# Gate and up products of block 1 as two 64-row halves in two banks

## What was changed

In block 1 (no convolution), all iterations but the first one after a norm take a new path. Each 128-row product becomes two products of 64 rows, rows 0 to 63 and rows 64 to 127, issued one after the other. In the first pass over the panel the upper rows go to column block 0 (bank 0) and the lower rows to column block 1 (bank 1); in the second pass the column blocks and banks are swapped. Between the passes TensorE waits for the first pass's last product (`halves_made`). The path covers 80 panels, with 96 products each.

```diff
--- before.py
+++ after.py
@@ -146,7 +146,7 @@
     wp = weight_panels(w)
     return dict(kind="gu", iters=n // 2, shapes=[(KD, 2 * P)] * 2, n=n, wait_h=norm_first, gemv=gemv, lanes=lanes, conv=conv, k0=k0, N=N, ctx=ctx,
                 dma=lambda i, j: [(None, wp[:, :, ds((j if conv is None else 1 - j) * FF + k0 * P + (i * 2 if j else i) * (P if j else 2 * P), 2 * P)])],
-                totals=dict(g_read=n // 2, product=n // 2, hid_hi=n // 2, hid_lo=n // 2,
+                totals=dict(g_read=n // 2, product=n // 2, hid_hi=n // 2, hid_lo=n // 2, halves_made=0 if conv is not None else 2 * (n // 2 - norm_first),
                             g_affine=n // 2 if conv is not None else 0, g_conv=n // 2 if conv is not None else 0,
                             u_affine=n // 2 if conv is not None else 0,
                             **(dict(u_first=1, u_first_affine=1, first_product=1, first_hi=1, first_lo=1) if conv is not None else {})))
@@ -2630,7 +2630,35 @@
                 N, p0 = st["N"], st["p0"]
                 inner = st.get("inner")
 
+                def by_row_halves(i):
+
+                    views = [[w_view(t, j, st["shapes"][j]) for t in (w_hi, w_lo)] for j in range(2)]
+                    rows_ = [slice(t * HD, (t + 1) * HD) for t in range(2)]
+                    if st is streams[2]:
+
+                        pe.wait_ge(sem["hc_in"], KD // 2)
+                    for j, bank in enumerate((ps_g, ps_u)):
+                        for swapped in range(2):
+                            if not swapped:
+                                read = ("g_read", "product")[j]
+                                pe.wait_ge(sem["w_split_lo"], p0 + i * 2 + j + 1)
+                                pe.wait_ge(sem[read], b[read] + i)
+                            else:
+                                pe.wait_ge(sem["halves_made"], b["halves_made"] + 2 * (i - st["wait_h"]) + j + 1)
+                            whi, wlo = views[j]
+                            for k in range(KD):
+                                mhi, mlo = (t[:, k * N:(k + 1) * N] for t in (h_hi, h_lo))
+                                for n, (wt, m) in enumerate(((whi, mhi), (whi, mlo), (wlo, mhi))):
+                                    for t in range(2):
+                                        c = 1 - t if swapped else t
+                                        ins = nc.tensor.matmul(bank[:, c, 0:N], wt[rows_[t], k, c * P:(c + 1) * P], m[rows_[t], :],
+                                                               start=(swapped == 0 and k == 0 and n == 0), stop=(swapped == 1 and k == KD - 1 and n == 2))
+                            ins.then_inc(sem["panel_used" if swapped else "halves_made"], 1)
+
                 def one(i, last):
+                    if st["conv"] is None and not (st["pre"] and isinstance(i, int) and i == 0):
+                        by_row_halves(i)
+                        return
                     for j, bank in enumerate((ps_g, ps_u)):
                         if st["ctx"]:
                             pe.wait_ge(sem["w_part_lo"], p0 + i * 2 + j + 1 - ctx_first)
```

## What the kernel has to compute

```python
def swiglu(h, w_gu, w_down):
    gu = h @ w_gu
    g, u = jnp.split(gu, 2, axis=-1)
    return (jax.nn.silu(g) * u) @ w_down
...
    h = modulate(x, g_norm[l, 0], mod[:, 0], mod[:, 1])
    x = x + 0.5 * mod[:, 2][:, None, :] * swiglu(h, w_ffn1_gu[l], w_ffn1_down[l])
...
    h = modulate(x, g_norm[l, 2], mod[:, 6], mod[:, 7])
    x = x + 0.5 * mod[:, 8][:, None, :] * swiglu(h, w_ffn2_gu[l], w_ffn2_down[l])
```

## Baseline

| | before |
|---|---|
| time, median of 3 runs | 3669.26 us (3668.59 to 3672.66) |
| span of the profiled execution | 3665.2 us |
| TensorE products busy | 3609.4 us, 98% of the span, 25844 instructions |
| TensorE weight loads busy | 3005.3 us, 82% of the span, 25844 instructions |
| VectorE / ScalarE / GpSimd busy | 50% / 39% / 44% of the span |
| chain that ended last | TensorE 92%, VectorE 3%, ScalarE 2% |
| granted TensorE clock | 9 (90% of full speed or more) in all 40 slices |

### One profiled run, no edit

The page is one execution under the profiler, slowest core; times in us unless marked ns, Lnnn a source line. Parts: engine busy times, 40 slices in busy tenths (PEclk is TensorE's granted clock), DMA queues, the critical chain, the costliest instruction groups (busy, mean ns, idle before and its releaser), DMA issues.

```text
span 3665.2 us, 65989 instructions
## 1 busy us (share of the span) xinstructions
PE 3609.4 (98%) x25844; PEld 3005.3 (82%) x25844; DVE 1825.1 (50%) x3439; ACT 1426.8 (39%) x2027; POOL 1621.2 (44%) x1330
## 2 busy tenths in 40 slices
PE   7999999999999999999999999999999999999998
PEld 6888878888888887888897767888889988888887
DVE  6435565554775655763645444444427433343333
ACT  4322364322432245432234444443436533435333
POOL 2444444445454444445541003345458843334543
PEclk9999999999999999999999999999999999999999
DMA  8665525575555442445420001122245522212332
GB/s 258 190 186 162 149 59 161 184 223 168 183 176 189 151 115 65 157 155 159 139 74 20 15 25 36 58 94 90 90 136 165 159 69 70 75 58 92 92 99 85
DMA packets 560423, 442.81 MB, mean 121 GB/s; under 512 B 60452, under 2 KB 558157, under 8 KB 559949
## 3 DMA queue, kind: packets, MB, share of 16 engines
q1 hardware_dynamic: 560205, 439.73, 39.0%
HBM read 432.65 MB, written 2.83 MB: 119 GB/s over the span
## 4 chain that ended last, share of the span: by engine, by line
PE 92%; DVE 3%; ACT 2%; issue 1%; POOL 1%; SPq 1%; DMA 0%; DVEq 0%; ACTq 0%; POOLq 0%
PE ps_all L2603 26%; PE ps_all L2604 25%; PE ps_all L2605 25%; PE ps_all L2106 2%; PE ps_all L2124 1%; PE ps_all L2588 1%; PE ps_all L2085 1%; PE ps_all L2575 1%; PE ps_all L2089 1%; PE ps_all L2236 1%; PE ps_all L2576 1%; PE ps_all L2256 1%; POOL w_lo L1012 1%; DVE prod_t L3549 0%; PE ps_all L2219 0%
## 5 line engine op out<-in xcount | busy, mean ns | idle before, releaser
L1012 POOL TENSOR_TENSOR w_lo<-raw,w_hi 128x512 fp32r<-128x512 f32 (+2 forms) x1124 | 1341.5, 1225 | 1882.2 <-ACT w_hi L1589 1802.2
L2603 PE MATMUL ps_all<-h_hi,w_hi 128*128 128x512 f32 (+1 forms) x2600 | 1010.4, 389 | 2.8 <-POOL w_lo L1012 2.2
L2605 PE MATMUL ps_all<-h_hi,w_lo 128*128 128x512 f32 (+1 forms) x2600 | 1004.1, 386 | 0.0
L2604 PE MATMUL ps_all<-h_lo,w_hi 128*128 128x512 f32 (+1 forms) x2600 | 1003.9, 386 | 0.0
L1589 ACT ACTIVATE w_hi<-raw 128x2048 fp32r<-128x2048 f32 (+4 forms) x277 | 471.4, 1702 | 1275.5 <-PE ps_all L2605 1268.4
L2603 PEld LDWEIGHTS ps_all<-h_hi,w_hi 128*128 128x128 f32 x2600 | 488.7, 188 | 111.0 <-issue 11.1
L2605 PEld LDWEIGHTS ps_all<-h_hi,w_lo 128*128 128x128 f32 x2600 | 488.6, 188 | 98.7
L2604 PEld LDWEIGHTS ps_all<-h_lo,w_hi 128*128 128x128 f32 x2600 | 488.9, 188 | 96.9
L2603 PE MATMUL ps_all<-hid_hi,w_hi 128*128 128x512 f32 (+1 forms) x1282 | 473.2, 369 | 2.1 <-POOL w_lo L1001 1.7
L2605 PE MATMUL ps_all<-hid_hi,w_lo 128*128 128x512 f32 (+1 forms) x1282 | 469.5, 366 | 0.0
L2604 PE MATMUL ps_all<-hid_lo,w_hi 128*128 128x512 f32 (+1 forms) x1282 | 469.4, 366 | 0.0
(11 more groups left out here) (460 smaller groups left out, 5129.0 us busy)
## 6 DMA issues: line engine op xcount, KB each, us to landing
raw<-in_w_ffn_gu_dram SPq DMA_DIRECT2D x88, 1024.0 KB, 5.2
g_raw<-in_w_mod_dram SPq DMA_DIRECT2D x66, 1024.0 KB, 7.4
raw<-in_ffn_w_in_dram SPq DMA_DIRECT2D x54, 1024.0 KB, 5.0
g_raw<-in_ada_w_dram SPq DMA_DIRECT2D x48, 1024.0 KB, 5.3
raw<-in_w_ffn_down_dram SPq DMA_DIRECT2D x32, 768.0 KB, 4.7
raw<-in_w_ffn_down_dram SPq DMA_DIRECT2D x32, 640.0 KB, 4.3
raw<-in_ffn_w_out_dram SPq DMA_DIRECT2D x22, 768.0 KB, 4.7
raw<-in_ffn_w_out_dram SPq DMA_DIRECT2D x20, 640.0 KB, 4.3
```

Of the source, the lines that this page charges most:

```text
L1012: ins = nc.gpsimd.tensor_tensor(v(w_lo), raw_view(st, i, j)[:, first:end, :], v(w_hi).bitcast(F32), ALU.subtract)
L2603: nc.tensor.matmul(o, whi, mhi, start=first, stop=False)
L2604: nc.tensor.matmul(o, whi, mlo, start=False, stop=False)
L2605: return nc.tensor.matmul(o, wlo, mhi, start=False, stop=last)
```

## Forecast, written ahead of the run

TensorE was taken as the bound (busy 98% of the span, 92% of the last chain). Equal pace of the pairs plus 80 stops, 22 to 30 us in all, gave 3699 us, range 3640 to 3850.

## Measured

Change in run time: +0.83%.

The changed kernel takes 3699.16 us (median of 4 runs, 3694.14 to 3701.59) against 3668.93 us before in the same runs: 30.2 us more, a ratio of 1.0083 with a 95% interval of 1.0069 to 1.0097 (25 to 36 us). It is slower, clear of the noise.

The account below looks back on a forecast made before the run.

Parts of the forecast that it names:

- TensorE's time there goes to the end whole: Block 1 gate and up panels: TensorE, busy 98% and 92% of the last chain, passes gains or losses on nearly whole.
- a pair of halves takes what one full product took: In 80 gate and up panels of block 1, two halves run side by side at the full product's 0.23 us pace.
- The stop: Mid-panel wait of TensorE for its own last product: 0.16 + 0.11 = 0.27 us, perhaps 0.37, times 80 = 22 to 30 us.
- The way to the other side: In the 80 panels, pairs hide the 0.01 us gap, saving 35 to 50 us against 22 of stops: about 3650 us.
- The worse case: In the 80 panels, 0.04 us more per pair over 3840 pairs, +154 us: 3850 us with the stops.

## Looking back

### Why the prediction was right

The main cause: TensorE now waits once per panel for its own last product, at 0.38 us a stop, and 80 stops make the 30.2 us (3668.93 to 3699.16 us, ratio 1.0083). With the row halves kept and the stop and swap taken out, the kernel took 3668.14 us against 3669.53 before (0.9999, 0.9989 to 1.0008); with the old full-row products and the stop alone it took 3698.24 us (1.0078); with three stops per panel 3757.45 us (1.0243). The forecast was 3699 us.

- That TensorE's time there goes to the end whole was right. The panels' own extra, 80 x (11.26 - 10.88) = 30.4 us by the timeline, is the 30.2 us of the end; the chain that ended last is 92% TensorE before and after.
- That a pair of halves takes what one full product took was right: 35 pairs take 7.94 us, 0.227 each, and 96 full products took 21.76 us, also 0.227 each. Each product filled all 128 rows before, so there was no idle half of the array for a pair to use. The ground given for it was weaker than it looked: in the attention, four records of 64 rows and 512 columns take 0.96 us, which was called far less than one after the other, but four full products of the changed panels take 4 x 0.227 = 0.91 us one after the other. The missing row is that of full products of the attention's own kind, plain fp32 that this kernel doesn't split into a high and a low part; it stands below.
- The stop was put at 0.27 us, perhaps 0.37 with the signal (semaphore), the forecast took the larger, and it measured 0.38. The terms: the last product's end beyond its usual follower and the signal, 0.45 - 0.23 = 0.22 (forecast 0.16 without the signal, which leaves 0.06 for it); the first product that waits for its weights, 0.33 - 0.23 = 0.10 (forecast 0.11); and about 0.05 that wasn't in the sum, for the next dozen products come 0.23 to 0.24 us apart before the pace is 0.2267 again. The allowance of 0.10 for the signal, which no row stood behind, was too large by 0.04, about what the slow restart took that was put at nothing. The two misses cancel, so that the forecast met the measured time to the microsecond is luck; that the stop is the whole cost is not.
- The way to the other side, pairs that hide the 0.01 us between full products for 35 to 50 us, didn't come: without the stop the kernel is level with the one before. The pairs keep the pace of the full rows, gap included. What the gap consists of wasn't tried.
- The worse case, 0.04 us more per pair (3850 us), didn't come either, and it rested on a misreading. In the attention, four records of 512 columns take 0.96 us and four of 256 take 0.53 us; the 0.10 us that doesn't grow with the columns was put down to each pair as 0.05 us. The trace of the kernel before, read pair by pair, shows it elsewhere (start us, duration us, engine, line, operation, tiles, shapes, count):

```profile
2001.78 0.59 PE L2085 MATMUL ps_all<-kn,qn 64*128 64x512 f32 x2
2002.21 0.38 PE L2087 MATMUL ps_all<-kn,qn 64*128 64x256 f32 x2
2002.43 0.38 PE L2087 MATMUL ps_all<-kn,qn 64*128 64x256 f32 x2
...
2307.09 1.89 PE L2464 MATMUL ps_all<-x,mean_m 128*128 128x256 f32 x8
```

Within a group, a pair of 512 columns is followed after 0.43 us (2001.78 to 2002.21) and one of 256 after 0.22 us (2002.21 to 2002.43), half of it, so a pair has no fixed part. The 0.10 us falls once per group, where another kind of product begins: the first pair of 512 columns, which follows products of another shape, takes 0.53 us instead of 0.43 (2001.25 to 2001.78), and the last pair of 256, before the products go over from 64 to 32 rows, 0.31 us instead of 0.22 (2002.43 to 2002.74). What in these changes takes the time wasn't tried. And the last row has the comparison that the forecast lacked: full products of plain fp32 with 256 columns start (1.89 - 0.38) / 7 = 0.22 us apart (0.38 us is the duration of one), as the pairs of 256 columns do. So in the attention, too, a pair takes what one full product of its kind takes.

The Trainium skill, TensorE: Matmul & The Clock Gate, section "Measured speedup vs the span model", puts the span of products that are packed into different parts of the array at the duration of one and some 4 ns for each further one. The trace agrees, as far as it shows hundredths: a pair of 64-row products lasts 0.39 us in all, as one does. Its examples fill rows that a small product leaves idle; here none were idle.

The Trainium skill, TensorEngine Tiling (Array Packing), section "Gotcha 1: PSUM Pressure", says that different row tiles cannot access the same PSUM bank at once and that software has to see to it. That is what the stop guards at the swap. No run here shows what would happen without it, since the run without the stop leaves each half its bank.

### What to carry to other kernels

Splitting a product over the row halves of the array gains nothing where the product fills all 128 rows already: 7680 half products took the time of 3840 full ones, to within a tenth of a per cent. A wait of TensorE for its own last product, where TensorE is the bound, costs 0.36 to 0.38 us here, with full rows and with row halves alike, so count such waits and multiply before any hope of gain. A wait whose signal has already come costs nothing that the timeline shows. To price a stop from a profile, take the product's duration less its pace (0.16 us here), add what the first product after a stop lasts longer (0.11), and allow for the signal (0.06) and a slow restart (0.05); TensorE's busy share hides it (98% before and after), the waits of the weight loads show it. And before a remainder of a merged row is put down to each of its products, look at their single starts: in the attention it fell once per group, where another kind of product began.

### What the runs showed of the hardware that was not expected

After a stop the products don't return to their pace at once. With the granted clock at full in that stretch, the 11 pairs from 293.10 us, the second pair after a stop, took 2.54 us instead of 2.49, and the full-row products with a stop also began slowly (starts at 293.31, 293.56 and 293.79 us). It is small, 0.05 us per stop, but 4 us over 80 of them. Traffic of the DMA is not its cause: after the next stop, at 304.03 us, nothing was transferred (last row below), and the 11 pairs from 304.36 to 306.90 us took 2.54 us again. The cause stays open.

The windows of the kernel after around two stops (us from the span's start: length; busy us and count of products, weight loads, VectorE, ScalarE and GpSimd; granted clock, 1.00 being the higher of its two levels; share and GB/s of the DMA) show the clock, the third number from the end:

```profile
292.70:293.80 1.10, 1.04 (x10) 0.86 (x10) 0.00 (x0) 0.00 (x0) 1.10 (x2) 1.00 1.07 371
293.80:295.90 2.10, 2.10 (x22) 1.71 (x20) 0.00 (x0) 0.00 (x0) 0.53 (x1) 1.00 0.58 179
304.00:306.70 2.70, 2.67 (x24) 2.19 (x26) 2.55 (x7) 0.00 (x0) 2.58 (x3) 1.00 0.00 0
```
